# Two projection units interleaved by thirds among single-block units, with later prefetch at the start

**Profile.** One profiled execution on the slowest core, in us unless ns is written; L12 is line 12 of the kernel. 1 busy time (PEld: TensorE's weight loads), 2 busy tenths in 40 slices (PEclk: granted clock), 3 DMA queues, 4 the chain that ended last, 5 costly groups with the idle time before them and its releaser, 6 DMA issues.

```text
span 488.9 us, 7890 instructions; the slowest of 8 cores (479.7 to 488.9 us)
## 1 busy us (share of the span) xinstructions
PE 460.9 (94%) x3214; PEld 436.0 (89%) x3214; DVE 282.4 (58%) x517; ACT 210.0 (43%) x344; POOL 91.7 (19%) x53
## 2 busy tenths in 40 slices
PE   7799996989999999999999999999999999999792
PEld 7697676989999999999999999989999999999792
DVE  2233444244285276568659558646868659667374
ACT  4436721131222341331224222128786696776932
POOL 0343400001300120110110101040540430431100
PEclk9799999999999999999999999998999999999987
DMA  7999539992342522202211211311343133223401
GB/s 194 322 303 313 194 120 299 362 286 100 107 180 86 172 89 86 87 7 80 88 44 44 87 44 43 130 44 54 92 182 134 50 98 111 72 88 98 130 3 44
DMA packets 18619, 61.94 MB, mean 127 GB/s; under 512 B 2584, under 2 KB 3864, under 8 KB 18072
## 3 DMA queue, kind: packets, MB, share of 16 engines
q1 hardware_dynamic: 18584, 61.44, 39.3%
HBM read 57.68 MB, written 3.76 MB: 126 GB/s over the span
## 4 chain that ended last, share of the span: by engine, by line
PE 84%; DMA 5%; ACT 4%; DVE 2%; POOL 2%; SPq 1%; issue 1%; POOLq 0%; ACTq 0%; DVEq 0%
PE bank L528 19%; PE bank L530 18%; PE bank L529 18%; PE bank L545 14%; DMA wraw<-in_w_stream 5%; PE bank L708 3%; PE bank L783 3%; PE bank L700 2%; POOL wlo L508 1%; PE bank L773 1%; ACT r_tva L1014 1%; PE bank L800 1%; PE bank L824 1%; PE bank L643 1%; PE bank L625 1%
## 5 line engine op out<-in xcount | busy, mean ns | idle before, releaser
L528 PE MATMUL bank<-xs,whi 128*128 128x344 f32 (+1 forms) x432 | 140.3, 325 | 0.4 <-ACT r_tva L1014 0.3
L529 PE MATMUL bank<-xs,whi 128*128 128x344 f32 (+1 forms) x432 | 137.8, 319 | 0.0
L530 PE MATMUL bank<-xs,wlo 128*128 128x344 f32 (+1 forms) x432 | 137.4, 318 | 0.0
L508 POOL TENSOR_TENSOR wlo<-wraw,whi 128x1024 fp32r<-128x1024 f32 x26 | 63.7, 2448 | 251.5 <-ACT whi L842 251.5
L528 PEld LDWEIGHTS bank<-xs,whi 128*128 128x128 f32 x432 | 81.2, 188 | 1.7 <-issue 1.3
L530 PEld LDWEIGHTS bank<-xs,wlo 128*128 128x128 f32 x432 | 81.2, 188 | 0.0
L529 PEld LDWEIGHTS bank<-xs,whi 128*128 128x128 f32 x432 | 81.2, 188 | 0.0
L1089 DVE SCALAR_TENSOR_TENSOR cy<-xpad,par,cy 128x1031 f32<-128x1031 f32 x54 | 75.9, 1406 | 1.9
L545 PE MATMUL bank<-x_own,wraw 128*128 128x132 f32 (+1 forms) x544 | 69.7, 285 | 5.2 <-DMA wraw<-in_w_stream 3.8
L545 PEld LDWEIGHTS bank<-x_own,wraw 128*128 128x128 f32 x544 | 66.4, 196 | 8.3 <-DMA wraw<-in_w_stream 4.1
L861 ACT ACTIVATE xpad<-bank 128x344 f32<-128x344 f32 x36 | 16.4, 455 | 63.8 <-PE bank L530 63.7
(11 more groups left out here) (276 smaller groups left out, 763.0 us busy)
## 6 DMA issues: line engine op xcount, KB each, us to landing
wraw<-in_w_stream SPq DMA_DIRECT2D x91, 512.0 KB, 4.3
x_raw<-in_xT SPq DMA_DIRECT2D x8, 514.0 KB, 8.7
m_raw<-in_memT SPq DMA_DIRECT2D x4, 256.0 KB, 5.8
ck<-in_cache_k SPq DMA_DIRECT2D x1, 1024.0 KB, 6.8
cv<-in_cache_v SPq DMA_DIRECT2D x1, 1024.0 KB, 14.2
out_mem_kT<-kT SPq DMA_DIRECT2D x1, 1024.0 KB, 18.6
out_mem_v<-vm SPq DMA_DIRECT2D x1, 1024.0 KB, 20.2
w_rg<-in_w_rg SPq DMA_DIRECT2D x8, 128.0 KB, 3.0
```

Of the source, the lines that this page charges most:

```text
L508: nc.gpsimd.tensor_tensor(wlo[:, n % SLOTS, :], wraw[:, n % SLOTS, :], whi[:, hi_slot(n), :].bitcast(F32), ALU.subtract).then_inc(lo_pool, 1)
L528: mm(out, lh, rh, start=first, stop=False, skip_group_check=skip)
L529: mm(out, lh, rl, start=False, stop=False, skip_group_check=skip)
L530: return mm(out, ll, rh, start=False, stop=last, skip_group_check=skip)
```

**Timings so far.**

- median of 3 runs: 492.54 us (490.18 to 511.45)
- the profiled execution's own time: 490.92 us
- its slowest core's span: 488.9 us
- TensorE busy (matmuls): 460.9 us, 94%
- VectorE, ScalarE, GpSimd busy: 282.4, 210.0, 91.7 us
- chain that ended last: TensorE 84%, DMA 5%, ScalarE 4%
- HBM read, written: 57.68 MB, 3.76 MB

**Computes.**

```python
proj = xf @ w_in
rg_x, rg_gate, ssd_xbc, ssd_z, ssd_dt, xa_q, xa_gate = split(proj)
# A: causal conv (4 taps) + gated linear recurrence (RG-LRU)
rg_out = rg_lru(causal_conv(rg_x)) * silu(rg_gate)
# B: causal conv + silu on x, B, C; chunked scan (SSD); gated RMS norm
xbc = silu(causal_conv(ssd_xbc)); dt = softplus(ssd_dt + bias)
ssd_out = rmsnorm((ssd(x, dt, a, B, C) + d * x) * silu(ssd_z)) * g
# C: attention of q to 256 memory tokens (keys, values projected from mem,
#    or cached ones for the sample tokens), 4 heads of 256
xa_out = softmax(q k^T / 16) v * silu(xa_gate)
y = layernorm(alpha * x + concat(rg_out, ssd_out, xa_out) @ w_out)
```

**Modification.** The schedule puts the thirds of P 0 and P 1 between Q and XG units, and the order after the attention is new. The unit after unit 1 is asked for only when all four parts of the memory have been split. The split memory (m_l, m_h) has space of its own, over which only xpad and cy lie, so the cached keys (ck) may be loaded without waiting for the V units, and xpad and cy may be written as soon as those are done. The low-part work for P 2 may run ahead by two units. The zeroing of xpad and cy moves to a step of its own (MIXP), and `late` is loaded earlier.

```diff
@@ -96,19 +96,16 @@
     for t in range(2 * NT):
         s += [("K", t) if t < NT else ("V", t - NT)]
         s += [("DT", t - NT - 1)] if t > NT else []
-    s += [("Q", 0), ("DT", NT - 1)]
-    for t, chain in enumerate(("DTA", "DTB", "DTC", "DTH", "DTF")):
-        s += [("Q", 1 + t), (chain, 0)]
-    s += [("Q", 6), ("DTG", 0), ("Q", 7), ("XG", 0), ("AS", 0), ("XG", 1), ("AS", 1), ("XG", 2), ("XGS", 0), ("BS", 0), ("DTD", 0),
-          ("XG", 3), ("AT", 0), ("XG", 4), ("DTT", 0), ("AT", 1), ("BPT", 0), ("XG", 5), ("XGS", 1),
-          ("XG", 6), ("AO", 0), ("BO", 0), ("XG", 7), ("XGS", 2), ("AO", 1), ("BOT", 0), ("MIXA", 0)]
 
     def thirds(name, i):
         return [(name, i), (name + "M", i), (name + "L", i), (name + "X", i)]
-    s += thirds("P", 0) + [("C", 0), ("C", 1), ("OX", 0), ("OX", 1), ("CV", 0)]
-    s += thirds("P", 1)[:3] + [("CS", 0), ("S", 0), ("PX", 1), ("OX", 2), ("BT", 0), ("CV", 1)]
-    s += thirds("P", 2)[:3] + [("S", 1), ("PX", 2), ("OX", 3), ("BT", 1), ("CB", 0), ("OX", 4), ("OX", 5), ("SMP", 0), ("EA", 0),
-                               ("BC", 0), ("EA", 1), ("EA", 2), ("CV", 2), ("OX", 6), ("OX", 7)]
+    s += [("Q", 0), ("DT", NT - 1), ("Q", 1), ("DTA", 0), ("MIXP", 0), ("Q", 2), ("DTB", 0), ("P", 0), ("Q", 3), ("DTC", 0), ("Q", 4),
+          ("DTH", 0), ("PM", 0), ("Q", 5), ("DTF", 0), ("Q", 6), ("DTG", 0), ("PL", 0), ("Q", 7), ("PX", 0), ("XG", 0), ("AS", 0),
+          ("XG", 1), ("AS", 1), ("P", 1), ("XG", 2), ("XGS", 0), ("BS", 0), ("DTD", 0), ("CV", 0), ("PM", 1), ("AT", 0), ("XG", 3),
+          ("DTT", 0), ("XG", 4), ("AT", 1), ("PL", 1), ("BPT", 0), ("XG", 5), ("XGS", 1), ("PX", 1), ("XG", 6), ("AO", 0), ("BO", 0),
+          ("XG", 7), ("XGS", 2), ("AO", 1), ("BOT", 0), ("MIXA", 0), ("P", 2), ("C", 0), ("C", 1), ("OX", 0), ("CV", 1), ("PM", 2),
+          ("CS", 0), ("S", 0), ("OX", 1), ("S", 1), ("BT", 0), ("PL", 2), ("OX", 2), ("PX", 2), ("OX", 3), ("BT", 1), ("CB", 0),
+          ("OX", 4), ("OX", 5), ("SMP", 0), ("EA", 0), ("BC", 0), ("EA", 1), ("EA", 2), ("CV", 2), ("OX", 6), ("OX", 7)]
 
     for t in range(NT + 1):
         first, middle, end, copy = thirds("P", 3 + t) if t < NT - 1 else thirds("R", t - NT + 1)
@@ -198,7 +195,7 @@
 def split_due(n):
 
     def ahead(u):
-        return AHEAD if u < 2 * NT else 1 if ORDER[u] == ("P", 0) else 3
+        return AHEAD if u < 2 * NT else 2 if ORDER[u] == ("P", 2) else 3
     return len([j for j, u in enumerate(SPLIT) if u <= n + ahead(u) and (j < SPLITS or SPLIT[j - SPLITS] < n)])
 
 
@@ -273,8 +270,8 @@
         with ExitStack() as a:
             with ExitStack() as c:
                 m_raw = sb(c, "m_raw", [P, NT, NM])
-            with ExitStack() as c:
-                m_l, m_h = sb(c, "m_l", [P, NT, NM], F32R), sb(c, "m_h", [P, NT, NM], F32R)
+            m_l, m_h = sb(a, "m_l", [P, NT, NM], F32R), sb(a, "m_h", [P, NT, NM], F32R)
+            sb(a, "apart", [P, 2 * 2 * PADW - 2 * NT * NM])
             a_p, a_pt = sb(a, "a_p", [P, MH, NM]), sb(a, "a_pt", [P, MH, 2, Q])
             ck, cv = sb(a, "ck", [P, NT, NM]), sb(a, "cv", [P, 2, D])
             kT, vm = sb(a, "kT", [P, NT, NM]), sb(a, "vm", [P, 2, D])
@@ -434,6 +431,8 @@
             load_memory(2)
             load_memory(3)
             for n in range(1, UNITS):
+                if n == 2:
+                    sp.wait_ge(m_lod, 4)
                 load_unit(n)
                 kind, i = ORDER[n]
                 if n == 4:
@@ -442,10 +441,9 @@
                     sp.dma_start(par[:], A["par"]).then_inc(par_in, 16)
                 if NT - 1 <= n < 2 * NT - 1:
                     load_x(n - NT + 1)
-                if kind == "XG" and i == 2:
+                if kind == "Q" and i == 0:
                     sp.dma_start(late[:], A["late"]).then_inc(late_in, 16)
                 if kind == "Q" and i == 3:
-                    sp.wait_ge(*filled("V", 4, 1))
                     sp.dma_start(ck[:], A["cache_k"]).then_inc(ck_in, 16)
                 if kind == "Q" and i == 6:
                     sp.dma_start(cv[:], A["cache_v"]).then_inc(cv_in, 16)
@@ -942,9 +940,11 @@
                 elif kind[0] in "PR" and kind[1:] in ("M", "L", "X"):
 
                     if (kind, i) == ("PM", 0):
-                        enter_recurrences(act)
+                        act.wait_ge(*filled("V", 4, 1))
                     padded(kind[0] + {"M": "", "L": "M", "X": "L"}[kind[1]], i)
                 elif kind == "S":
+                    if i == 0:
+                        enter_recurrences(act)
                     act.wait_ge(conv_done, i + 1)
                     if i:
                         act.wait_ge(silu_done, i)
@@ -1173,11 +1173,13 @@
                         if p == 0:
                             own.did(last)
                     last.then_inc(read[k], 1)
-                elif kind == "MIXA":
-                    enter_recurrences(dve)
+                elif kind == "MIXP":
+                    dve.wait_ge(*filled("V", 4, 1))
                     own.did(nc.vector.memset(xpad[:, :, 0:K1], 0.0))
                     own.did(nc.vector.memset(cy[:, :, G0:K1], 0.0))
                     own.settle()
+                elif kind == "MIXA":
+                    enter_recurrences(dve)
                     tt(blk_m[BOTH], d_sel[BOTH].unsqueeze(2).to_broadcast([2 * NH, NH, Q]),
                        d_part[BOTH, 0:Q].unsqueeze(1).to_broadcast([2 * NH, NH, Q]), ALU.mult).then_inc(blocks_set, 1)
                     tt(blk_e[BOTH], d_tile[BOTH].unsqueeze(2).to_broadcast([2 * NH, NT, OT]),
@@ -1263,6 +1265,8 @@
                         dve.wait_ge(*filled("GV", i - 2, 1))
                     if not ssd and i == 0:
                         dve.wait_ge(*filled("XT", NT - 1, 2))
+                    if ssd and i == 0:
+                        dve.wait_ge(late_in, 16)
                     step(copy(x[:, S0 - K1:S0], state[:, ch, :]))
                     own.did(copy(edge[:, ch, 0:K1], x[:, SEQ:SEQ + K1]))
                     own.did(copy(edge[:, ch, K1:2 * K1], x[:, PADW - K1:PADW]))
```

**Forecast.** TensorE was taken to bound the kernel; opening -5, interleaving -2, C 0 wait +4, B tile wait +5 and low clock +1.5 gave about +3.5 us on 491.5: 495 us, range 486 to 502.

**After the run.** The edit cost 3.7% of the run time.

The change makes the kernel slower: 509.5 and 509.8 us, against 490.2 to 492.5 us before; the ratio is 1.0372, 95% interval 1.0312 to 1.0431. (Executions in which the cores of one die showed a lower clock than the others are left out here and in all that follows; with them the median of the changed kernel is 517.84 us.) The forecast was 495 us, 486 to 502.

What follows compares the result with a forecast made beforehand.

Steps and rivals of the forecast that it cites:

- a gain of 7 us: Before the attention's end: 5 us gained in the opening and 2 us from interleaving thirds of B units.
- What bounds the kernel: Whole kernel: TensorE, busy 460.9 of 488.9 us, so the change wins only where it idles or runs at low clock.
- The later request at the start: Opening: memory and two units have the DMA engines alone, so K units reach even pace about 5 us earlier.
- The interleaved stage: Q units: interleaved thirds hide about 7 us of loss, about 5 us of new wait arises, so 2 us gained.
- 7 us of old loss: Q units' stage: 3.8 us load wait, 1.4 us VectorE wait and low clock lose about 7 us, hidden by interleaving.
- 5 us of new wait for the second B unit (P 1): Interleaved stage: unit requested only after the first's last third, behind the key store, then split 3.5 us; about 5 us wait.
- The wait for C 0: After attention: its load follows 2.7 us of mask, state and gate issues, covered by 3.8 us work; about 4 us wait.
- The wait for the B tile: After attention: about 12 us from C 1's copy to silu, 7.4 us of TensorE work covering; about 5 us wait.
- The low clock: Behind the two later waits, for C 0 and the first B tile: slow TensorE clock adds 1 to 2 us.
- best case of 485 us: Whole kernel: opening returns all 8 us, second B unit lands in time, same two later waits; 485 us.

**Why the prediction was wrong.**

The main cause of the 18 us: behind the attention TensorE waits twice, 6.9 us for the load of the first C unit and 5.0 us for VectorE's silu of the first B tile, and works at about half clock for 3 to 6 us behind each (0.56 and 0.50), which took 4.2 us more. With the mask, state and gate loads put behind the next units in the SyncE queue, and the B tile's transposes put two steps later, the changed kernel took 492.3 us in place of 509.6, ratio 1.0013 to the kernel before; with the first of these edits alone the ratio was 1.0195, with the second alone 1.0208. The other cause of the miss is a gain of 7 us that was forecast ahead of these waits, and of which the profiled execution shows nothing.

- **What bounds the kernel: right.** TensorE does, and the time moved only where it idled or slowed. From P 3 on the two kernels take 316.2 and 315.1 us.
- **The later request at the start: mis-sized.** The forecast gave it 5 us. Alone in the kernel before it brought 1.6 us (490.18 us, ratio 0.9941 to 0.9986). The step that failed is that the K units would reach their pace 5 us earlier once memory and two units had the DMA engines to themselves: in the changed kernel ScalarE's splits at the even pace stand at 28.1 and 30.9 us, where they stood at 28.4 and 31.2 before. In the kernel with the later request alone the DMA engines were idle for part of 10 to 20 us (busy share 0.56 for 1.00), so the next units came later, and a wait for GpSimd's split (1.05 us in the changed kernel, 1.16 before) stood as it had.
- **The interleaved stage: gain and price right in kind, its sum wrong.** The forecast took 7 us of old loss away and set 5 us of new wait for the second B unit (P 1) against it. The new waits were 0.8 us for XG 1 and 4.8 us for P 1, close to that; but behind them the granted clock was 0.50 for 5.6 us, and P 1's first third took 6.5 us where the next took 3.9. With the opening, the stretch up to the attention's end became 0.9 us longer instead of 7 us shorter. The cause that was named, the store of the keys lying in the queue ahead of P 1, is shown: added to the two edits above, the store put three loads later took the wait from 5.6 to 0.7 us, and the kernel took 487.1 us, 0.8% less than before the change.
- **The wait for C 0: seen, too small.** About 4 us were forecast, 6.9 us measured. The mis-sized term is the time from issue to landing: 4 us of wait leave room for about 5 us of it (4 + 3.8 of work - 2.7 of issues), and it took 7.5 us. The mask, 512 KB of states and the gates had just been issued ahead of it. The trace before already had this: the weight unit issued behind the same loads took 7.6 us there, against a median of 4.3. The Trainium skill, "DMA: Bandwidth & Descriptors", section "Queues, rings and completion order", has each DMA engine take the descriptors of one ring in order; the landing times of 7.5 and 7.6 us agree with that. With mask, states and gates issued behind C 0 and its successors, no core waited for C 0, but that edit also freed C 0 from the wait for the attention's end.
- **The wait for the B tile: right.** 5 us forecast from a chain of 12 us on VectorE; the chain took 12.0 us and the wait was 5.0. With the transposes put later it vanished, and the ratio to the kernel before fell from 1.0372 to 1.0208.
- **The low clock: right in kind, too small.** 1 to 2 us were forecast for all waits. In the stage behind the attention it cost 4.2 us: the two C units took 5.42 us in place of 3.87, the B tile's transposes 1.94 in place of 1.04, and the third of P 2 behind them 5.65, where the third before them took 3.89. Behind the wait for P 1 it cost 2.6 us more. The forecast's best case of 485 us leaves out its own term for the clock; with it the same terms give about 487. The granted clock was 0.50 from 168 to 174 us, the level of 1.2 GHz, and 1.00 again from 157.5 to 163.4 us, between the two waits. The Trainium skill, "Advanced Engine Details and Errata", section "Clock Domains", says that the array's clock is gated to 1.2 GHz when idle; the trace agrees: the low stretches at 107, 150 and 168 us each follow an idle one (4.8, 6.9 and 5.0 us).
- **A wait not foreseen:** 1.8 us for the split of P 3 (1.0 us with both edits). P 2 now comes ahead of the C units and holds its slot of the ring until the end of its last third at 175.6 us, and by the timeline the loads of the last OX units and of P 3 queue behind that.

In sum: the two waits behind the attention were forecast at 9 us and took 11.9; the split of P 3 and the clock in that stage add 6.0 us, of which 1 to 2 were forecast; and of the 7 us of gain expected ahead of it, the profiled executions show none (the stretch up to the attention's end took 0.9 us more). The other parts of the change, such as the earlier load of the cached keys, were not tried alone.

**What to carry to other kernels.**

When long work is moved out of a stage to fill a hole elsewhere, list what it covered where it stood: here P 0 and P 1 had hidden a queue that waits for the attention's end and a chain of 12 us on VectorE. In a queue that is walked in order, put the loads that are needed soon ahead of any wait and of bulk that is needed late. Price a new wait of TensorE together with the slow matmuls behind it: here 13.7 us of waits came with 4.2 us of low clock. And take the landing time of a load from one that stood behind the same loads (7.6 us), not from the median of all (4.3 us).

**What was not expected of the hardware.**

The price of a wait in clock did not follow its length. The wait of 6.9 us for C 0 was followed by 3.4 us at 0.56, the one of 5.0 us for the B tile by 5.6 us of work at 0.50, and the one of 4.8 us for P 1 by 5.6 us at 0.50. With the transposes put later, a wait of 7.1 us for C 0 made the two C units take 6.34 us; behind the wait of 6.9 us they took 5.42, and 3.87 at full clock.

The first loads of the group behind the attention also moved little. Windows of after, from the mask's issue to C 0's start:

```profile
141.00:144.20 3.20, 2.67 (x17) 2.38 (x16) 3.20 (x2) 0.46 (x1) 0.00 (x0) 1.00 0.37 41
144.20:150.60 6.40, 0.02 (x1) 0.02 (x1) 0.14 (x1) 0.00 (x0) 0.00 (x0) 0.70 0.91 279
```

For 3.2 us, with the mask (128 rows of 512 bytes) at the head, the engines moved 41 GB/s, and 279 GB/s once the large loads were under way. The states' load was issued only at 141.7 us, so part of this is time in which little had been asked for; how much is the small rows wasn't tried.
